# Bias and mask of the nearest compressed keys carried in the idle 64 rows of their score matmul

## The edit

The 64 idle rows of QS now hold a table TCq: 16 rows with the bias rounded to bf16, 16 with the rest of it, and one row with the mask. `qf` copies it in before query block 0 and again before each token block from 3 on, once the last selected score of the block before is done. The idle rows of kcT hold the matching 128 columns of EW, copied by `kce` for each query block and group after that group's compressed score of the query block before. The second matmul of compressed tiles is gone. `qm` still overwrites the rows of QS with the selection mask after the compressed scores.

```diff
+    for base in (0, 64):
+        ew[base + 32 + np.arange(16), 135 - np.arange(16)] = 1.0
+        ew[base + 48 + np.arange(16), 135 - np.arange(16)] = 1.0
+        ew[base + 16, 136:] = 1.0
@@ attention_groups, after mask(u) and the last two tiles of the unit
+        if i < 6:
+            G.append((0, [("kce",) + units[i + 2]]))
@@ between(b), at its end
-    return L + [("vrs", b + 1)]
+    if b >= 2:
+        L += [("qf", b + 1)]
+    return L + [("kce", 4 * b + 4, 0), ("kce", 4 * b + 4, 1), ("vrs", b + 1)]
@@ plan
-    A[240][1].append(("tabs",))
+    A[240][1].extend([("tabs",), ("qf", 0)])
@@ bias_tables
         if tile.kind == "c":
-            near = 128 - 8 * tile.c + 128 * tile.keys
-            return [(EW[:, near:near + 128], TCn[:, g, :, :])] if near >= 0 else []
+            return []
@@ TensorE, sc
+            q.wait_ge(*S["qf"].at(b if b >= 3 else 0, 1))
...
+                    q.wait_ge(*S["kce"].at(tile.c, g))
@@ VectorE
+        def qf(b):
+            q.wait_ge(*S["tabs"].all())
+            if b:
+                q.wait_ge(*S["sc"].at(LAST_OF[4 * b - 1, 1, "s"]))
+            for g in range(2):
+                sr = slice(64 * (1 - g), 64 * (1 - g) + 64)
+                v.tensor_copy(out=QS[sr, g, :, :, :].rearrange("p c h q -> p c (h q)"),
+                              in_=TCq[sr].rearrange("p h q -> p (h q)").unsqueeze(1).to_broadcast([64, 4, 512])).then_inc(*S["qf"].up(b, g))
+
+        def kce(c, g):
+            sr = slice(64 * (1 - g), 64 * (1 - g) + 64)
+            if c:
+                q.wait_ge(*S["sc"].at(LAST_OF[c - 1, g, "c"]))
+            else:
+                q.wait_ge(*S["cpl"].all())
+                q.wait_ge(*S["memset"].all())
+            for nt in cmp_tiles(c):
+                near = 128 - 8 * c + 128 * nt
+                if near >= 0:
+                    op = v.tensor_copy(out=kcT[g][sr, 128 * nt:128 * nt + 128], in_=EW[sr, near:near + 128])
+                elif near == -8:
+                    op = v.memset(kcT[g][sr, 128 * nt:128 * nt + 128], 0.0)
+            op.then_inc(*S["kce"].up(c, g))
```

More of the change, by code:

```diff
@@ L111, in _static_consts @@
     ew = np.zeros((128, 256), np.float32)
-    ew[np.arange(16), 135 - np.arange(16)] = 1.0
-    ew[32 + np.arange(16), 135 - np.arange(16)] = 1.0
-    ew[64, 136:] = 1.0
+    for base in (0, 64):
+        ew[base + 32 + np.arange(16), 135 - np.arange(16)] = 1.0
+        ew[base + 48 + np.arange(16), 135 - np.arange(16)] = 1.0
+        ew[base + 16, 136:] = 1.0
     c["c_ew"] = ew
+    c["c_mrow"] = np.full((1, 512), -8.0 * BIG, np.float32)
+    c["c_low"] = np.where(np.arange(128) % 64 >= 48, -1.0, 0.0).astype(np.float32).reshape(128, 1)
     c["c_ident"] = np.eye(128, dtype=np.float32)
@@ L169 @@
 COMPUTE = (
-    "memset tabmm tabcp tabs0 tabs wst hbmm hbias "
+    "memset tabmm tabcp tabs0 tabs qf kce wst hbmm hbias "
     "sq add ssum ln rt h xf gate up th t act dmm dn "
@@ L487 @@
 PLAN = plan()
+LAST_OF = {(t.c, t.g, t.kind): i for i, t in enumerate(TILES) if t.last}
 USES = []
@@ L568, in build @@
     TS1 = sb("TS1", [128, 2, 4, 128], F16)
-    TCn = sb("TCn", [128, 2, 4, 128], BF16)
+    TCq = sb("TCq", [128, 4, 128], BF16)
+    lowcol = sb("lowcol", [128, 1], F32)
     EW = sb("EW", [128, 256], BF16)
@@ L653, in x_landed @@
         return S["%s%d" % ("xld" if b < 3 else "xlp", b % 3)].at(b, 7)
-    TABLES = [(TD, 129, 1, 128), (TS1, 257, 1, 128), ((TCn[0:16], TCn[32:48]), 113, 16, 16)]
+    TABLES = [(TD, 129, 1, 128), (TS1, 257, 1, 128), (TCq, 113, 16, 16)]
     def bias_tables(tile):
@@ L953, in tabl @@
             table, off, step, np_ = TABLES[i % 3]
-            act.dma_start(out=stage[i][0:np_, :].rearrange("p (h q) -> p h q", h=4),
-                          in_=bass.AP(fsc, i // 3 * 4 * 512 + off, [[step, np_], [512, 4], [1, 128]])).then_inc(*S["tabld"].dma(i))
+            g = i // 3
+            for part, row in enumerate((96 - 64 * g, 112 - 64 * g) if table is TCq else (0,)):
+                act.dma_start(out=stage[i][row:row + np_, :].rearrange("p (h q) -> p h q", h=4),
+                              in_=bass.AP(fsc, g * 4 * 512 + off, [[step, np_], [512, 4], [1, 128]])).then_inc(*S["tabld"].dma(i, part))
         def sq(ni, k):
@@ L1127, in setup @@
             v.memset(VCF[:, :, :, 0:64], 0.0).then_inc(*S["memset"].up("VCF"))
-            v.memset(TCn[:], 0.0).then_inc(*S["memset"].up("TCn"))
+            v.memset(TCq[:], 0.0).then_inc(*S["memset"].up("TCq"))
             v.memset(impb[:, 0:1], 1e6).then_inc(*S["memset"].up("impb"))
@@ L1141, in tabs @@
             q.wait_ge(*S["memset"].all())
-            v.memset(TCn[64:65, :, :, :], -8.0 * BIG).then_inc(*S["tabs0"].up("mask"))
+            q.wait_ge(*S["cpl"].all())
             for g in range(2):
-                for ti, (table, off, step, np_) in enumerate(TABLES):
+                for ti, (table, off, step, np_) in enumerate(TABLES[:2]):
                     src = stage[3 * g + ti][0:np_, :].rearrange("p (h q) -> p h q", h=4)
[L1146 to L1152, removed]
+                    v.tensor_scalar(out=table[:, g, :, :], in0=src, scalar1=8.0, scalar2=None, op0=ALU.mult).then_inc(*S["tabs"].up(g, ti))
+                rs = slice(96 - 64 * g, 128 - 64 * g)
+                src, high = stage[3 * g + 2][rs, :], PT[5][rs, :]
+                v.tensor_scalar(out=high, in0=src, scalar1=8.0, scalar2=None, op0=ALU.mult).then_inc(*S["tabs0"].up(g, "high"))
+                v.tensor_scalar(out=src, in0=src, scalar1=8.0, scalar2=None, op0=ALU.mult).then_inc(*S["tabs0"].up(g, "all"))
+                q.wait_ge(*S["tabs0"].at(g, "all"))
+                v.scalar_tensor_tensor(out=TCq[rs].rearrange("p h q -> p (h q)"), in0=high, scalar=lowcol[rs, 0:1], in1=src,
+                                       op0=ALU.mult, op1=ALU.add).then_inc(*S["tabs"].up(g, 2))
@@ L1387, in vector_program @@
         setup()
-        walk(dict(wst=wst, tabs=tabs, add=add, hn=hn, t=t_step, act=act_step, dr=dr_step, qk=qk, vw=vw, vn=vn, gadd=gadd, hg=hg, kc32=kc32_step, kct=kct,
+        walk(dict(wst=wst, tabs=tabs, qf=qf, kce=kce, add=add, hn=hn, t=t_step, act=act_step, dr=dr_step, qk=qk, vw=vw, vn=vn, gadd=gadd, hg=hg, kc32=kc32_step, kct=kct,
                   vc=vc, lmax=lmax, lrec=lrec, imp0=lambda c, g: imp(c, g, 0), imp1=lambda c, g: imp(c, g, 1), imp2=lambda c, g: imp(c, g, 2),
@@ L1402, in small_constants @@
             p.dma_start(out=EW[:], in_=dr["c_ew"]).then_inc(*S["cpl"].dma("EW"))
+            p.dma_start(out=lowcol[:], in_=dr["c_low"]).then_inc(*S["cpl"].dma("low"))
+            q.wait_ge(*S["memset"].at("TCq"))
+            for row in (16, 80):
+                p.dma_start(out=TCq[row:row + 1].rearrange("p h q -> p (h q)"), in_=dr["c_mrow"]).then_inc(*S["cpl"].dma("mrow", row))
             p.dma_start(out=w2sb[:], in_=dr["w2"]).then_inc(*S["cpl"].dma("w2sb"))
```

## What the kernel has to compute

```python
for c in range(32):                                   # query block, tpos = 128*c + arange(128)
    dist_c = tpos[:, None] - cmp_end[None, :]         # cmp_end = 16*n + 31
    valid_c = dist_c >= 0
    s_c = einsum('bghqd,bgnd->bghqn', qb, kc) * 64**-0.5 + rb[:, :, t5_bucket(dist_c)]
    p_c = softmax(where(valid_c, s_c, -1e30)) * valid_c
    o_c = einsum('bghqn,bgnd->bghqd', p_c, vc)
    # p_c also ranks 64 key blocks; the top 16 feed the selected branch;
    # a window branch covers the last 512 keys; y = gated sum of the three
```

## Where the time went without the edit

| | |
|---|---|
| timed | 3428.44 us (3415.49 to 3441.38) |
| the profiled execution's own time | 3121.44 us |
| its span, slowest core (3) | 3118.9 us |
| spans of the 8 cores | 3099.3 to 3118.9 us |
| mean granted TensorE clock | 0.984 to 0.987 of full speed |
| busy: TensorE, VectorE, ScalarE, GpSimd | 93%, 44%, 50%, 10% |
| chain that ended last | TensorE 74%, DMA 14%, VectorE 4%, ScalarE 4% |
| TensorE idle before L883 on KS (1056 matmuls) | 10.4 us |

### Its profile

How to read it: one execution, slowest core, us unless ns; L and a number is a source line. 1 busy time by engine, 2 the same in 40 slices (tenths; PEclk the granted TensorE clock), 3 DMA queues, 4 the chain that set the end, 5 groups by cost and what they waited for, 6 DMA issues and landing times.

```text
span 3118.9 us, 58274 instructions; the slowest of 8 cores (3099.3 to 3118.9 us)
## 1 busy us (share of the span) xinstructions
PE 2890.8 (93%) x19040; PEld 1404.7 (45%) x19040; DVE 1369.4 (44%) x2888; ACT 1562.1 (50%) x2806; POOL 323.0 (10%) x607
## 2 busy tenths in 40 slices
PE   5979989999879999999899999999999999899997
PEld 2434434454334544455444554445544455355533
DVE  4444353445335553453535435344354442543153
ACT  1253242444325553376525765267652687688631
POOL 2324422011341100000000100001000000000000
PEclk9989999999999999999999999999999999999999
DMA  9999989657795444434354434534245332422244
GB/s 165 155 179 215 218 159 166 146 159 175 169 215 164 148 132 135 151 114 123 123 167 122 139 88 139 171 95 135 87 142 167 91 105 79 132 72 73 82 145 124
DMA packets 224267, 434.00 MB, mean 139 GB/s; under 512 B 29251, under 2 KB 49475, under 8 KB 222828
## 3 DMA queue, kind: packets, MB, share of 16 engines
q1 hardware_dynamic: 152268, 275.11, 30.0%
q0 software_dynamic: 69424, 154.04, 24.3%
q10 hardware_dynamic: 2288, 1.13, 0.3%
HBM read 454.61 MB, written 60.36 MB: 165 GB/s over the span
## 4 chain that ended last, share of the span: by engine, by line
PE 74%; DMA 14%; DVE 4%; ACT 4%; issue 3%; POOL 1%; SPq 0%; DVEq 0%; ACTq 0%; POOLq 0%
PE psb L754 16%; PE psb L731 16%; PE psb L741 16%; PE psb L883 10%; PE psb L909 6%; PE psb L935 3%; DMA scr_wg<-W 3%; PE psb L768 2%; DMA scr_wd<-W 2%; DMA scr_wu<-W 2%; PE psb L885 2%; DMA W<-wg 2%; DMA W<-w 1%; DMA W<-wd 1%; PE psb L784 1%
## 5 line engine op out<-in xcount | busy, mean ns | idle before, releaser
L1086 ACT ACTIVATE PT<-psb 128x512 bf16<-128x512 f32 x1452 | 830.8, 598 | 433.0 <-PE psb L885 216.3
L731 PE MATMUL psb<-hF,W 128*128 128x512 bf16 x2816 | 762.8, 383 | 31.8 <-DMA W<-wg 18.5
L741 PE MATMUL psb<-hF,W 128*128 128x512 bf16 x2816 | 756.2, 381 | 13.5 <-DMA W<-wu 8.5
L754 PE MATMUL psb<-actT,W 128*128 128x512 bf16 x2816 | 708.5, 379 | 21.7 <-DMA W<-wd 21.2
L1182 DVE SCALAR_TENSOR_TENSOR th<-th,psb 128x512 f32<-128x512 f32 x352 | 242.1, 688 | 666.1 <-ACT th L995 665.7
L995 ACT ACTIVATE th<-psb 128x512 f32<-128x512 f32 x352 | 210.2, 597 | 583.5 <-PE psb L731 576.9
L883 PE MATMUL psb<-QS,KS 128*128 128x512 bf16 x1056 | 398.5, 379 | 10.4 <-ACT PT L1086 10.4
L731 PEld LDWEIGHTS psb<-hF,W 128*128 128x128 bf16 x2816 | 256.8, 98 | 291.9 <-issue 59.2
L909 PEld LDWEIGHTS psb<-Vs,PT 128*128 128x128 bf16 x4224 | 267.2, 98 | 246.9 <-issue 8.2
L741 PEld LDWEIGHTS psb<-hF,W 128*128 128x128 bf16 x2816 | 257.6, 98 | 266.4 <-issue 29.6
L754 PEld LDWEIGHTS psb<-actT,W 128*128 128x128 bf16 x2816 | 252.4, 98 | 270.1 <-issue 36.2
(11 more groups left out here) (165 smaller groups left out, 2424.8 us busy)
## 6 DMA issues: line engine op xcount, KB each, us to landing
W<-scr_wg SPq DMA_DIRECT2D x264, 256.0 KB, 2.8
W<-scr_wu SPq DMA_DIRECT2D x264, 256.0 KB, 2.9
W<-scr_wd SPq DMA_DIRECT2D x192, 256.0 KB, 2.7
W<-wg POOLq DMA_DIRECT2D x88, 256.0 KB, 9.9
W<-wu POOLq DMA_DIRECT2D x88, 256.0 KB, 10.1
W<-scr_wd SPq DMA_DIRECT2D x96, 192.0 KB, 2.4
W<-scr_wfm SPq DMA_DIRECT2D x72, 256.0 KB, 5.1
W<-wd POOLq DMA_DIRECT2D x64, 256.0 KB, 10.8
```

The source lines that it names most:

```text
L731: mm = pe.matmul(psb[bank_of["gate", n, f]][:, :], lhsT=wt[:, k, :], rhs=hF[:, k, :], start=k == 0, stop=k == 7)
L741: mm = pe.matmul(psb[bank_of["up", n, f]][:, :], lhsT=wt[:, k, :], rhs=hF[:, k, :], start=k == 0, stop=k == 7)
L754: mm = pe.matmul(psb[bank_of["dn", n, d]][:, :], lhsT=wt[:, f - 8 * s, :], rhs=actT[:, f, :], start=f == 0, stop=f == NF - 1)
L1086: act.activation(out=PT[t % 6][:, :], in_=psb[bank_of["sc", t]][:, :], func=AF.Exp, scale=0.125).then_inc(*S["ex"].up(t))
```

## Timing with the edit

About level: a run takes 0.31% less time than it did.

| | before | after |
|---|---|---|
| timed, median | 3124.47 us (31 runs) | 3116.43 us (33 runs) |
| ratio after to before | | 0.9969, 95% interval 0.9955 to 0.9983 |
| profiled execution: span of the slowest core | 3118.9 us | 3108.3 us |
| profiled execution: mean of the 8 spans | 3112.2 us | 3096.4 us |

The change makes the kernel faster by 0.31%, or 9.7 us (0.0031 x 3124.47; 5.3 to 14.1 us by the interval). That lies inside the 2% of "no change", on the side that was forecast, and outside the range given in microseconds. One plain word on the numbers: the ratio leaves out slow runs, in which one die has a lower granted clock (0.81 to 0.92 in those of after from 3302 us up, against 0.95 to 0.99 in the other die), and the two runs of before that the forecast had (3415.49 and 3441.38 us) are as long as these.

The account below looks back on a forecast made before the run. TensorE, busy 93% of the span, was taken to set the pace by issue time. From 3428 us, 16 us saved less 4 given back made 12, so 3416 us, range 3392 to 3438; within 2% had 0.94.

Parts of the forecast that it names:

- the saving: TensorE, compressed tiles: removing 66 matmuls at 0.22 us each saves 14.5 us at profiled pace, about 16 us at timed pace.
- the give-back: Projection stages: five QS fills hold VectorE while TensorE feeds activation steps, stalling it about 1 us each, some 4 us.
- the base: Whole kernel: the time before the change, taken as 3428 us, from which the net 12 us was subtracted.
- a factor of pace: Whole kernel: timed 3428 us against a profiled span of 3119, 1.10, used to scale 14.5 us to about 16.
- The price of VectorE's work: VectorE: QS fill copies at 1.7 to 3.0 us each, kcT copies or memsets 14 us in all; together 35 to 50 us.
- the path to a slower kernel: VectorE copies delay th and actT: 0.3 us for each of 68, 3 us per fill; 38 us back against 16, 3450 us.

## Looking back

### Why the prediction was right on the change and wrong on the time

**What the change is worth.** The forecast took 12 us off, and 9.7 us came off (ratio 0.9969, interval 0.9955 to 0.9983). The main cause of the gain is the one it named: TensorE sets the pace in attention, and a matmul of 512 columns that goes away gives back its issue slot, the 0.22 us from one start to the next, and not the 379 ns of its record. Shown by adding and by restoring: with the table matmul issued four times, attention of blocks 1 to 7 grew by 36.7 us for 174 matmuls, 0.211 us each; with the matmul put back beside all new copies it was 10.9 us longer than after and the kernel stood at 1.0003 of before. The Trainium skill, "TensorE: Matmul & The Clock Gate", section "Back-to-back issue gap", has two figures for 512 columns: N/2.4 + 2.5 ns at the full clock, 216 ns, for a single matmul by itself, and about 131 ns for each of a stream of weight loads and matmuls. This kernel runs such a stream and shows the first: 0.215 us a matmul where four stand in a row, each with its weight load. The measurement decides.

That 12 came so near 9.7 is in part luck: the saving was put at 16 us, where the runs give 12.5 to 14.2 (below), and the give-back at 4, where they give about 1. Both were too high, and in the difference the two errors nearly cancel.

**The failed step: the base.** The forecast put its 12 us on 3428 us and so came to 3416 us, with a range of 3392 to 3438. The kernel after takes 3116.43 us and the one before 3124.47. The two timed runs that it started from (3415.49 and 3441.38 us) lie 9 to 10% above the median of 31 runs, and it read their distance from the profiled execution as a factor of pace, 1.10, and even scaled the saving by it, from 14.5 to 16 us. The profiled execution had its own time beside it, 3121.44 us, with all eight cores at a granted clock of 0.984 to 0.987, 3 us from the later median. Twelve off 3124.47 would have been 3112. With one time at 3121 and two at 3415 and 3441, the range had to reach down to the first.

**The price of VectorE's work, too high by two to one.** A fill was put at 1.7 to 3.0 us a copy, from a memset and from writes that read float32 out of PSUM. It takes 0.688 us. All the new work is 20.9 us of copies and memsets, where 35 to 50 us were expected. A copy of bf16 to bf16 within SBUF is another kind of instruction than those two rows. The Trainium skill, "VectorE: DVE Perf Modes", section "Side-by-side: where the cycles go for N=2048 bf16", puts such a copy at about 693 ns in the fourfold mode; the trace agrees with 688.

**The give-back, 4 us expected, about 1 found.** The forecast had each of five refills of QS stall TensorE by about 1 us. With the copies left out, the four projection stages that have a refill beside a feed-forward layer were 1.1 us shorter in all than with them, and the kernel stood at 0.9967 of before against 0.9969.

The reason can be read in the trace of before: VectorE waited 1.64 us for ScalarE at just that place, and the copies fill that wait, 1.98 us of them in block 4 and 1.77 in the other blocks, so that they run over by 0.34 and 0.13 us. Only the excess reaches TensorE. With the fills made four times the hold in block 4 was 6.72 us, 5.08 us beyond the wait, and TensorE's idle time there rose from 1.16 us (before) to 6.26; with all copies made four times the hold was 10.59 us, the idle time 10.15, and the kernel took 1.67% more than before. The copies into kcT within attention, a unit ahead of their score, cost nothing that can be seen, as forecast: without them attention was no shorter (1391.7 against 1391.1 us). So the path to a slower kernel that the forecast named (copies between the steps that free TensorE's banks) exists, but starts only past VectorE's own wait.

**What it left out: the first block.** All 66 matmuls were priced alike. Eight of them are in the first block, where TensorE still waits for weights. With the table matmul issued 16 times there, 120 slots (26 us) cost 12 us (7 to 17), and TensorE's waits for weights in the first attention and its output projection fell from 9.0 us to 0.1. With it issued four times, the 24 more cost that stage nothing (177.6 us, against 177.8 in the kernel with the matmul put back, which issues it once, and 177.7 in the one without matmul and later copies). So the eight removed were worth somewhere between nothing and their 1.7 us. The sum then is 58 x 0.216 = 12.5 us, plus 0 to 1.7, less 1.1: 11.4 to 13.1 us. That is within the measured 5.3 to 14.1 us and above its middle; what makes up the 2 to 3 us between wasn't isolated, and may be noise.

### What to carry to other kernels

Price a removed matmul by the distance of two starts in the timeline, and only in stages in which TensorE waits for nothing; where it waits for weights, part of the slot, or all of it, turns into a longer wait. Price work moved to an engine off the path by what that engine itself waits for at that place: up to that wait it was free here, and beyond it every microsecond reached TensorE, less what TensorE had to spare at that place (0.9 us in one block of four), with a slower clock behind it. And before forecasting a time, set the timed runs beside the profiled execution's own time: 10% between them says that the base is unsure; it is no factor.

### What the runs showed of the hardware

**A wait of 2.0 us can be followed by half the clock.** In the attention of blocks 4 to 6, TensorE waits 1.99 to 2.00 us for ScalarE at one place a token block, in every kernel here. In some cores a stretch of 3.4 us at half the granted clock follows, in others none; and in these blocks, once their first 8 us are over, no such stretch stands anywhere else, in any of the eight profiled executions. The kernel after, core 3, windows of 10, 3.4 and 10 us around such a stretch (stretch, length, busy us of the engines, PEclk, DMA share, GB/s), and the wait before it:

```profile
2080.00:2090.00 10.00, 8.00 (x74) 4.12 (x71) 3.79 (x9) 8.32 (x15) 0.00 (x0) 1.00 0.29 79
2090.50:2093.90 3.40, 3.40 (x21) 1.60 (x19) 0.00 (x0) 1.94 (x3) 0.00 (x0) 0.51 0.14 21
2094.00:2104.00 10.00, 9.85 (x85) 5.29 (x83) 4.63 (x13) 8.16 (x16) 0.38 (x1) 1.00 0.24 71
```

```profile
2089.94 0.38 PE L893 MATMUL psb<-QS,KS 128*128 128x512 bf16 x1 [2.00 <-ACT PT L1098]
```

In the profiled execution of before, 3 of 24 such waits (3 token blocks, 8 cores) were followed by it, in that of after 12, and in the one with 120 matmuls more in the first block, whose late stages are those of before, 10. In the other five it was 4 to 11. So it varies between executions with the same work in these blocks, and the change isn't shown to cause it. A stretch costs some 1.7 us, an estimate from its 3.4 us at half the clock, so 9 more of them among 8 cores hide some 1.9 us of the gain a core in this pair of traces: compare stages over several profiled executions before a difference of that size is believed.

**Longer waits cost clock as well.** With all copies made four times TensorE waits 5.9, 10.15, 8.0 and 7.9 us in the four projection stages, and every core shows 6.8 to 10.2 us at half the clock in each, where before and after show none; a stage grew by 8.2 to 10.9 us. The kernel's 62 us over the kernel after, by the ratios, are more than the 39 us of its traced stages (36.6 and 2.1), which do account for the profiled execution (38 us over that of after). The two other runs behind the ratio are 15 and 25 us longer than the profiled one, with cores down to 0.973 and 0.961 of the clock; what lowered it there stays open.
